# Gate/up products of a feed-forward layer: the sixth product in the shared-weight form, the seventh in another bank

## The edit

In every group but the first of a layer (`early`) and its last (`last and par`), 20 groups in each of two layers, the sixth product (p = 5) also runs with one 512-column matmul for each high weight, into both halves of bank 3. The seventh (p = 6) then goes to the first half of bank 1, which held half of the fifth (p = 4), and waits for `c11_done`, VectorE's second read of that bank. On VectorE the fifth's second half is added ahead of `weights(1)`, `u2` is completed ahead of the wait for the fifth product, and the sixth's two halves are added in two passes.

```diff
# seven_product, TensorE
-bank, half = ((0, 0), (2, 0), (1, 1) if first else (0, 0), (2, 1), (1, 0), (3, 1), (3, 0))[p]
+bank, half = ((0, 0), (2, 0), (1, 1) if first else (0, 0), (2, 1), (1, 0),
+              *(((3, 1), (3, 0)) if first or last else ((3, 0), (1, 0))))[p]
...
+    if p == 6 and not first and not last:
+        wait(pe, c11_done, g + 1)
...
-if p == 4 and not first:
+if (p == 4 and not first) or (p == 5 and not first and not last):
     both = ps[:, 4 * par + bank, :].rearrange("p (h n) -> p h n", h=2)
     for k in ks:
         nc.tensor.matmul(both, op_w_hi[:, p, k * P:(k + 1) * P], x_op[:, :, k, x, :],
...
# group, VectorE, neither early nor (last and par); weights(0) and fourth_sum stand ahead in both
-wait(ve, op_used, op0 + 5)
-wait(ve, s1_done, g + 1)
-if not par:
-    wait(ve, h_new, i + PAIRS_F * l)
-nc.vector.tensor_tensor(to[:, 3, :], ps[:, b0 + 1, 0:N], s1[:, :], ALU.add).then_inc(s1_read, 1)
-weights(1)
-wait(ve, s1_read, g + 1)
-nc.vector.tensor_tensor(to[:, 3, :], ps[:, b0 + 1, N:S], to[:, 3, :], ALU.add).then_inc(c11_done, 1)
-wait(ve, u2_done, g + 1)
-nc.vector.tensor_tensor(u2, ps[:, b0, N:S], u2, ALU.add).then_inc(u2_full, 1)
-wait(ve, u2_full, g - 2 * l)
-nc.vector.tensor_tensor(w_u3[:, :, :], ps[:, b0 + 2, :].rearrange("p (h n) -> p h n", h=2),
-                        u2.unsqueeze(1).broadcast_to([P, 2, N]), ALU.add).then_inc(w_u3_done, 1)
-weights(2)
-wait(ve, op_used, op0 + 7)
-wait(ve, w_u3_done, g + 1)
-wait(ve, c11_done, g + 1)
-nc.vector.tensor_tensor(to[:, 2, :], ps[:, b0 + 3, N:S], w_u3[:, 0, :], ALU.add).then_inc(c12_done, 1)
-nc.vector.tensor_tensor(to[:, 0:2, :], ps[:, b0 + 2:b0 + 4, 0:N],
-                        w_u3[:, 1, :].unsqueeze(1).broadcast_to([P, 2, N]), ALU.add).then_inc(set_read, 1)
+wait(ve, u2_done, g + 1)
+nc.vector.tensor_tensor(u2, ps[:, b0, N:S], u2, ALU.add).then_inc(u2_full, 1)
+wait(ve, op_used, op0 + 5)
+wait(ve, s1_done, g + 1)
+if not par:
+    wait(ve, h_new, i + PAIRS_F * l)
+nc.vector.tensor_tensor(to[:, 3, :], ps[:, b0 + 1, 0:N], s1[:, :], ALU.add).then_inc(s1_read, 1)
+wait(ve, s1_read, g + 1)
+nc.vector.tensor_tensor(to[:, 3, :], ps[:, b0 + 1, N:S], to[:, 3, :], ALU.add).then_inc(c11_done, 1)
+weights(1)
+wait(ve, u2_full, g - 2 * l)
+nc.vector.tensor_tensor(w_u3[:, :, :], ps[:, b0 + 2, :].rearrange("p (h n) -> p h n", h=2),
+                        u2.unsqueeze(1).broadcast_to([P, 2, N]), ALU.add).then_inc(w_u3_done, 1)
+weights(2)
+wait(ve, op_used, op0 + 6)
+wait(ve, w_u3_done, g + 1)
+nc.vector.tensor_tensor(to[:, 2, :], ps[:, b0 + 3, 0:N], w_u3[:, 0, :], ALU.add).then_inc(c12_front, 1)
+wait(ve, op_used, op0 + 7)
+wait(ve, c11_done, g + 1)
+nc.vector.tensor_tensor(to[:, 0:2, :], ps[:, b0 + 1:b0 + 3, 0:N][:, ::-1],
+                        w_u3[:, 1, :].unsqueeze(1).broadcast_to([P, 2, N]), ALU.add).then_inc(c12_done, 1)
+wait(ve, c12_front, g - 2 * l)
+nc.vector.tensor_tensor(to[:, 2, :], ps[:, b0 + 3, N:S], to[:, 2, :], ALU.add).then_inc(set_read, 1)
```

More of the change, by code:

```diff
@@ L288, in trunk_kernel @@
         c11_done, u2_done, u2_full = sem("c11_done"), sem("u2_done"), sem("u2_full")
+        c12_front = sem("c12_front")
         set_read, gate_new, act_done, res_new = sem("set_read"), sem("gate_new"), sem("act_done"), sem("res_new")
@@ L1464, in group @@
                         down_x_lo(ve, l, 0, 0)
-                    wait(ve, op_used, op0 + 5)
-                    wait(ve, s1_done, g + 1)
-                    if not par:
-                        wait(ve, h_new, i + PAIRS_F * l)
[L1469 to L1472, removed]
-                        weights(1)
-                    else:
+                    if early or (last and par):
+                        wait(ve, op_used, op0 + 5)
+                        wait(ve, s1_done, g + 1)
+                        if not par:
+                            wait(ve, h_new, i + PAIRS_F * l)
+                        if early:
+                            nc.vector.tensor_tensor(to[:, 3, 0:P], ps[:, b0 + 1, 0:P], s1[:, 0:P], ALU.add).then_inc(c11_done, 1)
+                            nc.vector.tensor_tensor(to[:, 3, P:N], ps[:, b0 + 1, P:N], s1[:, P:N], ALU.add).then_inc(s1_read, 1)
+                            nc.vector.tensor_tensor(u2, ps[:, b0 + 1, N:S], s1[:, :], ALU.add).then_inc(u2_done, 1)
+                            weights(1)
+                        else:
+                            nc.vector.tensor_tensor(to[:, 3, :], ps[:, b0 + 1, 0:N], s1[:, :], ALU.add).then_inc(s1_read, 1)
+                            weights(1)
+                            wait(ve, s1_read, g + 1)
[3 more added lines that the diff above has]
+                                                u2.unsqueeze(1).broadcast_to([P, 2, N]), ALU.add).then_inc(w_u3_done, 1)
+                        if nxt is None:
+                            down_x_lo(ve, l, 0, 1)
+                        else:
+                            weights(2)
+                        wait(ve, op_used, op0 + 7)
+                        wait(ve, w_u3_done, g + 1)
+                        if early:
+                            ve.wait_ge(s1_read, g + 1)
+                        wait(ve, c11_done, g + 1)
+                        nc.vector.tensor_tensor(to[:, 2, :], ps[:, b0 + 3, N:S], w_u3[:, 0, :], ALU.add).then_inc(c12_done, 1)
+                        nc.vector.tensor_tensor(to[:, 0:2, :], ps[:, b0 + 2:b0 + 4, 0:N],
+                                                w_u3[:, 1, :].unsqueeze(1).broadcast_to([P, 2, N]),
+                                                ALU.add).then_inc(set_read, 1)
+                    else:
+                        wait(ve, u2_done, g + 1)
+                        nc.vector.tensor_tensor(u2, ps[:, b0, N:S], u2, ALU.add).then_inc(u2_full, 1)
+                        wait(ve, op_used, op0 + 5)
+                        wait(ve, s1_done, g + 1)
+                        if not par:
+                            wait(ve, h_new, i + PAIRS_F * l)
@@ L1475, in group @@
                         nc.vector.tensor_tensor(to[:, 3, :], ps[:, b0 + 1, 0:N], s1[:, :], ALU.add).then_inc(s1_read, 1)
-                        weights(1)
                         wait(ve, s1_read, g + 1)
                         nc.vector.tensor_tensor(to[:, 3, :], ps[:, b0 + 1, N:S], to[:, 3, :], ALU.add).then_inc(c11_done, 1)
-                    wait(ve, u2_done, g + 1)
-                    if not early and not (last and par):
-                        nc.vector.tensor_tensor(u2, ps[:, b0, N:S], u2, ALU.add).then_inc(u2_full, 1)
+                        weights(1)
@@ L1482, in group @@
                         wait(ve, u2_full, g - 2 * l)
-                    nc.vector.tensor_tensor(w_u3[:, :, :], ps[:, b0 + 2, :].rearrange("p (h n) -> p h n", h=2),
-                                            u2.unsqueeze(1).broadcast_to([P, 2, N]), ALU.add).then_inc(w_u3_done, 1)
-                    if nxt is None:
-                        down_x_lo(ve, l, 0, 1)
-                    else:
-                        weights(2)
-                    wait(ve, op_used, op0 + 7)
-                    wait(ve, w_u3_done, g + 1)
@@ L1491, in group @@
-                    if early:
-                        ve.wait_ge(s1_read, g + 1)
-                    wait(ve, c11_done, g + 1)
-                    nc.vector.tensor_tensor(to[:, 2, :], ps[:, b0 + 3, N:S], w_u3[:, 0, :], ALU.add).then_inc(c12_done, 1)
-                    nc.vector.tensor_tensor(to[:, 0:2, :], ps[:, b0 + 2:b0 + 4, 0:N],
-                                            w_u3[:, 1, :].unsqueeze(1).broadcast_to([P, 2, N]),
-                                            ALU.add).then_inc(set_read, 1)
+                        nc.vector.tensor_tensor(w_u3[:, :, :], ps[:, b0 + 2, :].rearrange("p (h n) -> p h n", h=2),
+                                                u2.unsqueeze(1).broadcast_to([P, 2, N]), ALU.add).then_inc(w_u3_done, 1)
@@ new lines, in group @@
+                        weights(2)
+                        wait(ve, op_used, op0 + 6)
+                        wait(ve, w_u3_done, g + 1)
+                        nc.vector.tensor_tensor(to[:, 2, :], ps[:, b0 + 3, 0:N], w_u3[:, 0, :], ALU.add).then_inc(c12_front, 1)
+                        wait(ve, op_used, op0 + 7)
+                        wait(ve, c11_done, g + 1)
+                        nc.vector.tensor_tensor(to[:, 0:2, :], ps[:, b0 + 1:b0 + 3, 0:N][:, ::-1],
+                                                w_u3[:, 1, :].unsqueeze(1).broadcast_to([P, 2, N]),
+                                                ALU.add).then_inc(c12_done, 1)
```

## The program it belongs to

```python
def swiglu_ffn(h, w_gate, w_up, w_down):
    return (jax.nn.silu(h @ w_gate) * (h @ w_up)) @ w_down

# in each layer
x = x + mixer(rms_norm(x, norm_mix_g[i]))
h = rms_norm(x, norm_ffn_g[i])
x = x + swiglu_ffn(h, ffn_w_gate[i], ffn_w_up[i], ffn_w_down[i])
```

## The kernel as it stood

| what | value |
|---|---|
| time, median of 3 runs | 1035.07 us (1035.04 to 1035.35) |
| profiled execution, its own time | 1035.23 us |
| span in the profile | 1033.4 us |
| TensorE matmul busy (PE) | 1025.5 us, 99% |
| VectorE busy (DVE) | 862.8 us, 83% |
| ScalarE busy (ACT) | 550.9 us, 53% |
| GpSimd busy (POOL) | 241.9 us, 23% |
| granted TensorE clock | 0.999 |
| share of the chain that ended last | PE 95%, DVE 2%, DMA 1%, ACT 1%, issue 1% |

### Its profile

How to read it: one execution, slowest core, us unless ns; L and a number is a source line. 1 busy time by engine, 2 the same in 40 slices (tenths; PEclk the granted TensorE clock), 3 DMA queues, 4 the chain that set the end, 5 groups by cost and what they waited for, 6 DMA issues and landing times.

```text
span 1033.4 us, 17349 instructions
## 1 busy us (share of the span) xinstructions
PE 1025.5 (99%) x6098; PEld 895.8 (87%) x6098; DVE 862.8 (83%) x1265; ACT 550.9 (53%) x819; POOL 241.9 (23%) x229
## 2 busy tenths in 40 slices
PE   9999999999999999999999999999999999999997
PEld 8888888999999999888877766789999999998886
DVE  5755659999999999998876677589999999999976
ACT  6312226755454455555566777456445445466565
POOL 6000001132232322331000257112233232323410
PEclk9999999999999999999999999999999999999999
DMA  7333342223323235989336421022323323279892
GB/s 207 105 99 103 100 123 81 79 85 122 105 98 122 81 122 153 193 197 242 99 131 143 104 69 54 21 82 82 123 89 114 112 91 122 84 181 216 177 230 81
DMA packets 121996, 124.55 MB, mean 121 GB/s; under 512 B 4840, under 2 KB 98208, under 8 KB 121952
## 3 DMA queue, kind: packets, MB, share of 16 engines
q1 hardware_dynamic: 109184, 99.04, 30.9%
q0 software_dynamic: 12736, 24.93, 13.2%
q10 hardware_dynamic: 32, 0.01, 0.0%
HBM read 117.67 MB, written 2.10 MB: 116 GB/s over the span
## 4 chain that ended last, share of the span: by engine, by line
PE 95%; DVE 2%; DMA 1%; ACT 1%; issue 1%; POOL 0%; ACTq 0%; DVEq 0%; POOLq 0%
PE ps L544 18%; PE ps L546 18%; PE ps L545 18%; PE ps L2032 7%; PE ps L2034 7%; PE ps L2033 7%; PE ps L1950 4%; PE ps L1969 4%; PE ps L2188 3%; PE ps L1953 2%; PE ps L1972 2%; PE ps L2249 2%; PE ps L2265 2%; DMA raw<-in_mla_w_uq 1%; DVE wgt L527 1%
## 5 line engine op out<-in xcount | busy, mean ns | idle before, releaser
L546 PE MATMUL ps<-x_op,op_w_lo 128*128 128x256 f32 x896 | 253.5, 283 | 0.0
L544 PE MATMUL ps<-x_op,op_w_hi 128*128 128x256 f32 x896 | 253.4, 283 | 0.0
L545 PE MATMUL ps<-x_op,op_w_hi 128*128 128x256 f32 x896 | 253.3, 283 | 0.0
L544 PEld LDWEIGHTS ps<-x_op,op_w_hi 128*128 128x128 f32 x896 | 171.3, 191 | 1.2 <-issue 1.1
L546 PEld LDWEIGHTS ps<-x_op,op_w_lo 128*128 128x128 f32 x896 | 171.4, 191 | 0.0
L545 PEld LDWEIGHTS ps<-x_op,op_w_hi 128*128 128x128 f32 x896 | 171.3, 191 | 0.1
L836 POOL TENSOR_TENSOR w_sum<-pair_raw 128x512 f32<-128x512 f32 x42 | 54.9, 1307 | 489.2 <-DMA pair_raw<-in_ffn_w_gate 254.9
L694 ACT ACTIVATE op_w_hi<-w_sum 128x1536 fp32r<-128x1536 f32 x88 | 93.0, 1059 | 76.7 <-PE ps L546 72.5
L700 DVE TENSOR_TENSOR op_w_lo<-w_sum,op_w_hi 128x1536 fp32r<-128x1536 f32 x88 | 113.8, 1293 | 0.0
L694 ACT ACTIVATE op_w_hi<-pair_raw 128x512 fp32r<-128x512 f32 x88 | 74.1, 842 | 34.3 <-PE ps L546 32.8
L700 DVE TENSOR_TENSOR op_w_lo<-pair_raw,op_w_hi 128x512 fp32r<-128x512 f32 x88 | 90.6, 1029 | 0.0
(11 more groups left out here) (275 smaller groups left out, 2226.2 us busy)
## 6 DMA issues: line engine op xcount, KB each, us to landing
pair_raw<-in_ffn_w_gate SPq DMA_DIRECT2D x22, 1024.0 KB, 5.2
pair_raw<-in_ffn_w_up SPq DMA_DIRECT2D x22, 1024.0 KB, 5.2
raw<-in_conv_w_in SPq DMA_DIRECT2D x24, 512.0 KB, 3.8
raw<-in_ffn_w_down POOLq DMA_DIRECT2D x24, 512.0 KB, 7.8
side<-in_ffn_w_down SPq DMA_DIRECT2D x10, 512.0 KB, 5.8
side<-in_ffn_w_down POOLq DMA_DIRECT2D x10, 512.0 KB, 6.4
hid<-in_ffn_w_down SPq DMA_DIRECT2D x10, 512.0 KB, 12.6
raw<-in_conv_w_out SPq DMA_DIRECT2D x8, 512.0 KB, 3.6
```

The lines of the kernel that those rows point to most:

```text
L544: nc.tensor.matmul(acc, wh, xh, start=first, stop=False)
L545: nc.tensor.matmul(acc, wh, xl, start=False, stop=False)
L546: return nc.tensor.matmul(acc, wl, xh, start=False, stop=last)
```

## Expected

TensorE was taken to set the pace in the gate/up loop, with VectorE nearly full. A 0.03 us saving and a likely 0.03 us gap in each of 40 groups cancel: 1034.9 us, range 1033.3 to 1039.3 us.

## Timing with the edit

The kernel now needs 0.75% more time.

The changed kernel took 1042.92 us (median of 6 runs, 1042.31 to 1043.19), the kernel before 1035.05 us (6 runs beside it). The ratio is 1.0075, 95% interval 1.0065 to 1.0085: 7.9 us slower.

A forecast was written before the change was run, and what follows sets the result against it.

The forecast's parts named there:

- What the shared form saves: TensorE, sixth product in the gate/up loop: 1.40 us with wide matmuls instead of 1.43, 1.2 us over the run.
- The chain behind the fifth product: VectorE's two reads of the fifth's bank end near 355.23, seventh's load due 355.28; likeliest TensorE gap 0.03 us a group.
- the added pass of 0.35 us: VectorE, gate/up loop: one more 256-wide pass a group fits into its 0.65 us idle stretch before the fifth product's read.
- the steady group for all 40: Gate/up loop: the same saving and gap counted in each of 40 groups, 20 in each layer.
- The way to the slow side: Seventh's load on TensorE: late signal, load exposed, 0.13 us gap in 40 groups, 5.2 less 1.2 us, ending at 1039.1 us.

## Afterwards

### Why the prediction was wrong

The change was forecast to make no difference, 1034.9 us in a range of 1033.3 to 1039.3 us; it measured 1042.9 us, 7.9 us above the kernel before.

- **What the shared form saves.** Forecast: 0.03 us in each of 40 groups. Right: with GpSimd's two weight sums in the loop cut from 128x512 to 128x8 (not computed in full) and the seventh product moved to a bank that is free earlier, a group took 9.96 us instead of 9.985, and the kernel 1033.84 us against 1034.76.
- **The chain behind the fifth product.** Forecast: its two dependent reads end about 0.05 us ahead of the seventh's first weight load, so that a gap of 0.03 us is likely. With only GpSimd's sums cut short, and all of the change kept, the kernel took 1034.54 us and the seventh came 0.01 us late. The chain is short enough when VectorE starts it in time; the small gap was not there.
- **The step that failed: the added pass of 0.35 us "fits into the 0.65 us of idle time".** It took the durations of VectorE's other operations from the old order. But the change moved `weights(1)` behind two PSUM reads, and GpSimd starts its first weight sum when `weights(1)` ends. Nothing but `w_u3` now separates that from the low part of the fourth weight sum (128x512), which has two SBUF inputs and stands still until GpSimd's sum is over: 1.49 us instead of 0.70. From start to start the pass asks for 0.33 us and the held low part for 0.78 us more, the 128x1024 low part gives 0.19 us back since it no longer meets GpSimd's second sum, 0.92 us in all, and VectorE had about 0.78 us to spare: 0.14 us too much. VectorE was busy 49.83 of 50 us, a group took 10.13 us, and TensorE, which now waits for `c11_done`, lost 0.15 us in each.
- **The start of a layer.** The forecast took the steady group for all 40. The first group with the new form finds VectorE late, which before cost nothing, and the seventh's weight load then waited 0.98 us in one layer and 1.02 us in the other.
- **The way to the slow side** was named as a late signal with an exposed load, 0.13 us in a group. The size in the steady loop was near (0.15 to 0.19 us), but its cause was given as the time a signal takes, and it is VectorE being full; the bound also left out the layers' first groups.

The main cause of the 7.9 us is that VectorE's sequence became longer than TensorE's, by the collision with GpSimd and the added pass together. Taking the collision away, with the sums cut short, gave 1034.54 us. With VectorE's new order, and so the collision, but without the added pass, the new wait and the sixth product's shared form, the kernel took 1035.20 us, with VectorE 79.72 of 80 us busy: full, but not over. No run has the pass and the collision without any new wait on TensorE, so what the pass alone adds, from 9.98 to 10.13 us a group, is read from the rows. Where TensorE waits matters less: with the seventh product in another bank, waiting for an earlier read, the kernel still took 1040.92 us. The difference, 7.9 - 6.2 = 1.7 us, is the price of the wait's place with a full VectorE, nearly all of it at the start of the layers (0.8 us less in each).

The Trainium skill, SBUF — State Buffer, section "SBUF: two separate sides", calls the interface that VectorE and GpSimd share an exclusive lock: whoever starts first has it for the whole instruction and the other blocks. The trace agrees in the case that matters here (a VectorE operation that began 0.36 us into a GpSimd sum of 1.30 us took 0.81 us longer than its 0.68), with the release 0.13 us ahead of the end of GpSimd's record.

Not tried: to hold GpSimd's sums back until the narrow low part is made, in the changed kernel. Whether the sums would then only collide with something else is open.

### What to carry to other kernels

Before a pass is put into another engine's idle time, redo that engine's schedule with the operations in their new order, and look at what the engines that it releases start: here a reorder of VectorE's reads, harmless by their own durations, put an operation with two SBUF inputs under a GpSimd sum, which cost 0.8 us a group, of which a smaller collision that went away gave 0.2 us back. A new wait from the pacing engine on a nearly full one turns every lateness of that one, also a harmless one at a stage's start, into lost time. In such a case, price the change in the first group of a loop as well as in the steady one.

### What was unexpected of the hardware

- A VectorE tensor_tensor of 128x512 with both inputs in SBUF takes 0.68 us alone and 1.49 us when it starts 0.36 us into a GpSimd tensor_tensor of 128x512; one of the same size with a PSUM input that starts inside GpSimd's second sum keeps its 0.68 us.
- When a VectorE operation stood waiting at the end of GpSimd's first sum, it went ahead of GpSimd's second, whose record is 1.63 us long; its shortest in the run is 1.29. So the two engines took turns.
- When a wait delays a product's first weight load, more is lost than the late start: the first matmul came 0.12 us late and three matmuls then took 0.43 instead of 0.36 us.
